# Four tiles of A ahead of stage S, the gates of D behind A, and softplus in the preamble

## The edit

The last four tiles of A (the factor `xv`) are now a section AX of their own, between C and S. Behind S come the four value tiles of D, then the eight other tiles of A, then the four gate tiles of D as section DS. ScalarE evacuates them in the new order; the square roots of the LRU stay with the eight tiles of A. VectorE forms the product of A ahead of the product of D, where it had been part of the first merge of XB. Softplus is computed in the preamble, ahead of the low parts of x, with one fused step (add, multiply) for each term of the series where there were two.

```diff
-SECTIONS = [("B", 1, (8, 8, 8, 8)), ("C", 4, (8, 8, 8, 8)), ("S", 1, (4, 8, 4, 4)), ("D", 2, (8, 8, 8, 8)),
-            ("A", 3, (8, 8, 8, 8)), ("XB", 4, (8, 4, 8, 4)), ...
+SECTIONS = [("B", 1, (8, 8, 8, 8)), ("C", 4, (8, 8, 8, 8)), ("AX", 1, (8, 8, 8, 8)), ("S", 1, (4, 8, 4, 4)),
+            ("D", 1, (8, 8, 8, 8)), ("A", 2, (8, 8, 8, 8)), ("DS", 1, (8, 8, 8, 8)), ("XB", 4, (8, 4, 8, 4)), ...
-EVAC = {"B": 0, "C": 4, "D": 20, "A": 28, "XB": 40, ...
+EVAC = {"B": 0, "C": 4, "AX": 20, "D": 24, "A": 28, "DS": 36, "XB": 40, ...
 # preamble, VectorE
                 dve.wait_ge(softplus_exp, 1)
+                did(V.tensor_scalar(lru[:, 2, :], lru[:, 1, :], 2.0, None, ALU.add))
+                did(V.tensor_scalar(lru[:, 5, :], lam[:, :], -1.0, 0.0, ALU.mult, ALU.max))
+                settle()
+                did(V.reciprocal(lru[:, 2, :], lru[:, 2, :]))
+                settle()
+                did(V.tensor_tensor(lru[:, 3, :], lru[:, 1, :], lru[:, 2, :], ALU.mult))
+                settle()
+                did(V.tensor_tensor(lru[:, 4, :], lru[:, 3, :], lru[:, 3, :], ALU.mult))
+                settle()
+                did(V.tensor_scalar(lru[:, 2, :], lru[:, 4, :], 2.0 / 17, None, ALU.mult))
+                for k in (15, 13, 11, 9, 7, 5, 3):
+                    settle()
+                    did(V.scalar_tensor_tensor(lru[:, 2, :], lru[:, 2, :], 2.0 / k, lru[:, 4, :], ALU.add, ALU.mult))
+                settle()
+                did(V.scalar_tensor_tensor(lru[:, 2, :], lru[:, 2, :], 2.0, lru[:, 3, :], ALU.add, ALU.mult))
+                settle()
+                did(V.tensor_tensor(lru[:, 5, :], lru[:, 5, :], lru[:, 2, :], ALU.add))
+                settle()
+                V.tensor_scalar(lru_scale[:, 0, :], lru[:, 5, :], -LRU_C, None, ALU.mult)
+                V.tensor_scalar(lru_scale[:, 1, :], lru[:, 5, :], LRU_C, None, ALU.mult).then_inc(softplus_done, 1)
+                dve.wait_ge(softplus_done, 1)
 # loads
+                    for s in range(RING):
+                        load("AX", 0, s, w_in[layer, 36 + s])
                     load("S", 0, 0, w_pool[layer])
...
-                    with sp.Fori(0, 5) as g:
-                        for s in range(RING):
-                            load("D", g, s, w_in[layer, 4 * g + (20 + s)])
+                    for s in range(RING):
+                        load("D", 0, s, w_in[layer, 20 + s])
+                    with sp.Fori(0, 2) as g:
+                        for s in range(RING):
+                            load("A", g, s, w_in[layer, 4 * g + (28 + s)])
+                    for s in range(RING):
+                        load("DS", 0, s, w_in[layer, 24 + s])
 # ScalarE
+                    for s in range(RING):
+                        step("AX", 0, s, ua[:, 2 * CA + s, :], following=WIDTH["S"][:2])
...
-                    for s in range(RING):
-                        step("D", 1, s, d_gate[:, s, :], ACT.Sigmoid)
-                    for g in range(3):
+                    for g in range(2):
                         for s in range(RING):
...
+                    for s in range(RING):
+                        step("DS", 0, s, d_gate[:, s, :], ACT.Sigmoid, following=WIDTH["XB"][:2])
 # VectorE, first layer
-                    if layer == 0:
-                        did(V.tensor_scalar(lru[:, 2, :], lru[:, 1, :], 2.0, None, ALU.add))
...
-                        for k in (13, 11, 9, 7, 5, 3, 1):
-                            settle()
-                            did(V.tensor_tensor(lru[:, 5, :], lru[:, 5, :], lru[:, 4, :], ALU.mult))
-                            settle()
-                            did(V.tensor_scalar(lru[:, 5, :], lru[:, 5, :], 2.0 / k, None, ALU.add))
...
-                    dve.wait_ge(evacuated, EVAC["D"] + 8)
+                    gb, gc, xv = ua[:, 0:CA, :], ua[:, CA:2 * CA, :], ua[:, 2 * CA:3 * CA, :]
+                    dve.wait_ge(evacuated, EVAC["A"] + 8)
+                    did(V.tensor_tensor(prompt_of(ext["a"], "a"), gc[:, :, 0:TP], xv[:, :, 0:TP], ALU.mult))
+                    did(V.tensor_tensor(samples_of(ext["a"], "a"), by_seq_all(gc), by_seq_all(xv), ALU.mult))
+
+                    dve.wait_ge(evacuated, EVAC["DS"] + 4)
                     did(V.tensor_tensor(prompt_of(ext["d"], "d"), d_val[:, :, 0:TP], d_gate[:, :, 0:TP], ALU.mult))
...
-                    dve.wait_ge(evacuated, EVAC["A"] + 12)
...
-                        if c == 0:
-                            did(V.tensor_tensor(prompt_of(ext["a"], "a"), gc[:, :, 0:TP], xv[:, :, 0:TP], ALU.mult))
-                            did(V.tensor_tensor(samples_of(ext["a"], "a"), by_seq_all(gc), by_seq_all(xv), ALU.mult))
-                            settle()
-                        elif c == 1:
+                        if c == 1:
```

More of the change, by code:

```diff
@@ L88, in number @@
     return RING * group(name, g) + s
-EVAC = {"B": 0, "C": 4, "D": 20, "A": 28, "XB": 40, "XC": 48, "XA": 56, "DG": 64, "OUT": 72, "WQ": 80, "U": 80}
+EVAC = {"B": 0, "C": 4, "AX": 20, "D": 24, "A": 28, "DS": 36, "XB": 40, "XC": 48, "XA": 56, "DG": 64, "OUT": 72, "WQ": 80, "U": 80}
 BRANCHES = {"XB": (1, 0), "XC": (2, 1), "XA": (0, 2), "DG": (3, 3)}
@@ L645, in _ @@
                         low(0, s)
-                    full_groups(1, 4)
+                    full_groups(1, 5)
                     narrow_group("S", 0)
-                    full_groups(FIRST["D"], 5)
+                    full_groups(FIRST["D"], 4)
                     for name in ("XB", "XC", "XA", "DG", "DP"):
@@ L748, in _ @@
                             tile("C", g, s, res[s], "x")
+                    for s in range(RING):
+                        tile("AX", 0, s, res[s], "x")
                     n = 0
@@ L768, in _ @@
                                 last.then_inc(*((extra_done, 1) if k < 3 else (half_done, count)))
+                    for s in range(RING):
+                        tile("D", 0, s, res[s], "x")
                     with pe.Fori(0, 2) as g:
                         for s in range(RING):
-                            tile("D", g, s, res[s], "x")
-                    with pe.Fori(0, 3) as g:
-                        for s in range(RING):
                             tile("A", g, s, res[s], "x")
+                    for s in range(RING):
+                        tile("DS", 0, s, res[s], "x")
                     def branch_pairs(name, src, g):
@@ L1006, in _ @@
                         for s in range(RING):
-                            step("C", 2 + g, s, yg[:, 4 * g + s, :], ACT.Gelu_apprx_tanh,
-                                 following=(8, 8) if g == 0 else WIDTH["S"][:2])
+                            step("C", 2 + g, s, yg[:, 4 * g + s, :], ACT.Gelu_apprx_tanh)
+                    for s in range(RING):
+                        step("AX", 0, s, ua[:, 2 * CA + s, :], following=WIDTH["S"][:2])
                     n = 0
@@ L1047, in _ @@
                     tanh_of(CC - 2)
-                    for s in range(RING):
-                        step("D", 1, s, d_gate[:, s, :], ACT.Sigmoid)
-                    for g in range(3):
-                        for s in range(RING):
[L1052 to L1058, removed]
+                    for g in range(2):
+                        for s in range(RING):
+                            step("A", g, s, ua[:, 4 * g + s, :])
+                            c = 4 * g + s
+                            act.wait_ge(lru_ratio, CC)
+                            if c > 1:
+                                act.wait_ge(scanned, c - 1)
+                            A(bank[5 + c % 2 * 2][:, 0:T], rg[:, c, :], ACT.Sqrt).then_inc(lru_root, 1)
+                    for s in range(RING):
+                        step("DS", 0, s, d_gate[:, s, :], ACT.Sigmoid, following=WIDTH["XB"][:2])
                     def gate_of(name, g, s, c, following=(8, 8)):
@@ L1329, in _ @@
                                 scaled_out(s)
-                    if layer == 0:
-                        did(V.tensor_scalar(lru[:, 2, :], lru[:, 1, :], 2.0, None, ALU.add))
-                        settle()
-                        did(V.reciprocal(lru[:, 2, :], lru[:, 2, :]))
-                        settle()
-                        did(V.tensor_tensor(lru[:, 3, :], lru[:, 1, :], lru[:, 2, :], ALU.mult))
-                        settle()
-                        did(V.tensor_tensor(lru[:, 4, :], lru[:, 3, :], lru[:, 3, :], ALU.mult))
-                        settle()
-                        did(V.tensor_scalar(lru[:, 5, :], lru[:, 4, :], 2.0 / 17, 2.0 / 15, ALU.mult, ALU.add))
-                        for k in (13, 11, 9, 7, 5, 3, 1):
-                            settle()
-                            did(V.tensor_tensor(lru[:, 5, :], lru[:, 5, :], lru[:, 4, :], ALU.mult))
-                            settle()
-                            did(V.tensor_scalar(lru[:, 5, :], lru[:, 5, :], 2.0 / k, None, ALU.add))
[L1345 to L1352, removed]
                     dve.wait_ge(padded, 1)
@@ L1467, in merge @@
                                 settle()
```

(10 more changed lines are left out.)

## The program it belongs to

```python
u = xn @ W_in            # columns: A 12 tiles of 128, B 4, C 16, D 8, gates 32
# A: y = B * conv3(C * x)
# B: trailing means of 2, 4, 8, 16 tokens, minus the token, per-group linear
# C: gelu(W_y x) * RG-LRU(conv4(W_x x)):
r  = sigmoid(xconv @ w_a + b_a); ig = sigmoid(xconv @ w_i + b_i)
log_a = -8.0 * r * softplus(-lam)
a = exp(log_a); bx = sqrt(-expm1(2 * log_a)) * (ig * xconv)
h_t = a_t * h_(t-1) + bx_t
# D: z = val * sigmoid(gate); LayerNorm(conv31(z)) -> swish
x += W_out(sum_k sigmoid(u_gate_k + b_k) * (mixer_k(u_k) @ P_k))
x += PEER(RMSNorm(x))
```

## The kernel as it stood

| | before |
|---|---|
| median of 3 runs (range) | 2455.98 us (2450.59 to 2456.01) |
| the profiled execution, its time and its span | 2461.97 us, 2460.1 us |
| TensorE busy | 2385.7 us, 97% |
| VectorE busy | 1841.4 us, 75% |
| ScalarE busy | 1411.0 us, 57% |
| GpSimd busy | 1442.6 us, 59% |
| 45 to 60 us: TensorE busy, matmuls | 15.00 us, 116 |
| 90 to 105 us: TensorE busy, matmuls, granted clock | 3.66 us, 15, 0.50 |
| 105 to 120 us: TensorE busy, matmuls, granted clock | 13.40 us, 94, 0.94 |

### Profiler output for the unedited kernel

The page is one execution under the profiler, slowest core; times in us unless marked ns, Lnnn a source line. Parts: engine busy times, 40 slices in busy tenths (PEclk is TensorE's granted clock), DMA queues, the critical chain, the costliest instruction groups (busy, mean ns, idle before and its releaser), DMA issues. The chain is left out here.

```text
span 2460.1 us, 57213 instructions
## 1 busy us (share of the span) xinstructions
PE 2385.7 (97%) x19398; PEld 2373.3 (96%) x19398; DVE 1841.4 (75%) x4040; ACT 1411.0 (57%) x3007; POOL 1442.6 (59%) x1144
## 2 busy tenths in 40 slices
PE   7799999999999999999998999999999999999998
PEld 7799999999999999999988999999999999999997
DVE  7768645798888877676685884649978898777765
ACT  5575465455666655555557645645566666555554
POOL 6588777799877721110076887779987777111100
PEclk9899999999999999999999999999999999999999
DMA  5355655456665577776553565545566666777753
GB/s 184 102 159 179 177 167 174 156 187 193 217 205 205 193 269 247 251 248 203 182 158 124 162 176 179 183 146 171 186 208 205 207 205 220 257 247 258 244 183 122
DMA packets 144231, 475.66 MB, mean 193 GB/s; under 512 B 22144, under 2 KB 26496, under 8 KB 143488
## 3 DMA queue, kind: packets, MB, share of 16 engines
q1 hardware_dynamic: 125264, 403.83, 50.9%
q0 software_dynamic: 18432, 67.12, 8.4%
q10 hardware_dynamic: 432, 3.54, 0.4%
HBM read 468.20 MB, written 6.22 MB: 193 GB/s over the span
## 5 line engine op out<-in xcount | busy, mean ns | idle before, releaser
L625 POOL TENSOR_TENSOR w_low<-raw,w_high 128x512 fp32r<-128x512 f32 x990 | 1300.7, 1332 | 327.1 <-ACT w_high L962 214.9
L962 ACT ACTIVATE w_high<-raw 128x512 fp32r<-128x512 f32 x1234 | 774.7, 633 | 786.4 <-PE bank L736 430.0
L705 PE MATMUL bank<-xn_high,w_high 128*128 128x256 f32 (+1 forms) x3136 | 815.1, 290 | 7.6 <-DVEq L1815 3.1
L706 PE MATMUL bank<-xn_low,w_high 128*128 128x256 f32 (+1 forms) x3136 | 802.6, 285 | 0.0
L705 PEld LDWEIGHTS bank<-xn_high,w_high 128*128 128x128 f32 x3136 | 591.6, 189 | 11.0 <-issue 6.0
L706 PEld LDWEIGHTS bank<-xn_low,w_high 128*128 128x128 f32 x3136 | 591.3, 189 | 0.2
L1841 DVE TENSOR_TENSOR w_low<-raw,w_high 128x512 fp32r<-128x512 f32 x512 | 356.1, 697 | 215.3 <-ACT w_high L962 206.7
L705 PE MATMUL bank<-c_hi,w_high 128*128 128x256 f32 x1984 | 490.1, 280 | 3.7 <-ACT w_high L962 3.7
L706 PE MATMUL bank<-c_lo,w_high 128*128 128x256 f32 x1984 | 490.0, 280 | 0.0
L705 PEld LDWEIGHTS bank<-c_hi,w_high 128*128 128x128 f32 x1984 | 374.0, 188 | 4.1 <-ACT w_high L962 4.1
L706 PEld LDWEIGHTS bank<-c_lo,w_high 128*128 128x128 f32 x1984 | 373.9, 188 | 0.0
(11 more groups left out here) (316 smaller groups left out, 3557.3 us busy)
## 6 DMA issues: line engine op xcount, KB each, us to landing
raw<-w_u SPq DMA_DIRECT2D x256, 512.0 KB, 3.7
raw<-w_v SPq DMA_DIRECT2D x256, 512.0 KB, 3.6
raw<-w_in_t SPq DMA_DIRECT2D x136, 512.0 KB, 3.6
raw<-w_q SPq DMA_DIRECT2D x32, 512.0 KB, 3.6
raw<-w_ab SPq DMA_DIRECT2D x32, 256.0 KB, 3.0
raw<-w_c SPq DMA_DIRECT2D x16, 512.0 KB, 3.8
raw<-w_out_t SPq DMA_DIRECT2D x16, 512.0 KB, 4.0
raw<-w_first SPq DMA_DIRECT2D x8, 512.0 KB, 4.2
```

The lines of the kernel that those rows point to most:

```text
L625: nc.gpsimd.tensor_tensor(w_low[slot][:, :, :], raw[s][:, 4 * half:4 * half + 4, :], w_high[slot][:, :, :].bitcast(F32), ALU.subtract)\
L705: nc.tensor.matmul(out, high, moving[0], start=start, stop=False)
L706: nc.tensor.matmul(out, high, moving[1], start=False, stop=False)
L962: A(w_high[2 * (s % 2) + half][:, :, :], raw[s][:, 4 * half:4 * half + 4, :], ACT.Copy)\
```

## Expected

TensorE, busy 97% of the span, was taken to set the time. Gaps closed 22.9 us, plus clock 2, minus preamble 1, minus late D product 1.5, gives 22.4 us off 2455.98: 2433.6 us, range 2428 to 2442.

## Measured

The edit saved 0.97% of the run time.

The changed kernel takes 2431.81 us in the median of four runs (2426.17 to 2435.96), beside 2455.99 us (2450.59 to 2458.30) for the kernel before: the ratio is 0.9903, 95% interval 0.9883 to 0.9924, so 24.2 us (1.0%) faster. The profiled execution of the changed kernel is the slowest of its four runs, and that of the kernel before lies above all four of its own.

A forecast was written before the change was run, and what follows sets the result against it.

The forecast's parts named there:

- Four tiles of A cover the second layer's gap, and with softplus moved the first layer's too: Door of S: 12.4 us of tiles exceed 6.7 us; with softplus's 16.9 us they cover 16.2 us; 22.9 us gained.
- Softplus gives VectorE 16.9 us in the first layer: VectorE before first-layer pooling: softplus held it from 35.53 to 52.46 us; moved ahead, it gives back 16.9 us.
- The clock behind the gaps, 2 us: First matmuls after the gaps before S run at half the clock; closing the gaps saves 2 us for both layers.
- The preamble, 1 us: Softplus chain in VectorE's preamble: some 15 dependent steps of about 0.2 us, partly in 3.66 us idle; charged 1 us.
- the fear of 1.2 us per step: Softplus in the preamble: contention with GpSimd stretches steps to 1.2 us each, so the start slips by 14 us.
- The late product of D, 0.5 to 1 us in each layer, charged at 1.5 us: Before XB: D's product and first five taps, 12.55 us, begin later, against 12.5 us TensorE can run ahead; charged 1.5 us.
- The strongest way to the other side: D taps hold XB 12.55 us in both layers and preamble slips 14 us: about 2470 us; slower by over 0.3%, chance 0.02.

## Review

### Why the prediction was right

The forecast was 2433.6 us, range 2428 to 2442; the time is 2431.81 us. The main cause of the gain is that TensorE no longer stands at the door of stage S, where it needs two results of VectorE: it waited 16.2 us there in the first layer and 6.7 us in the second, and waits for neither result now. That is 22.9 us, beside 24.2 us gained. It is the sum of one execution: with softplus moved alone the second of these gaps measured 3.5 us instead of 6.7, with the same code in that layer. The gain is 1.8 us more than the 22.4 us forecast; the two charges that were too large, below, make up 2.2 us.

**Four tiles of A cover the second layer's gap, and with softplus moved the first layer's too.** Right. Four full tiles were put at 12.4 us of work, more than the 6.7 us of the second layer. TensorE now reaches S 8.0 us after VectorE has its first result there. With softplus put back where it had been, and so the tiles alone, the kernel is already 20.6 us faster than before (2437.83 beside 2458.40 us), with one gap of 6.9 us left in the first layer.

**Softplus gives VectorE 16.9 us in the first layer.** Right: pooling begins 16.5 us sooner, and TensorE finds the first result of VectorE ready for 11.3 us. But this is not 16.9 us of time. Softplus moved alone brings 14.0 us, and beside the tiles only some 3 us: the full change is at a ratio of 0.9903 to the kernel before and the tiles alone at 0.9915, a difference within their intervals. In the traces the tiles alone are 5.6 us behind the full change at the seventh merge of XB in the first layer, so what softplus brings beside the tiles is known only as some 3 to 6 us. Both parts shorten one gap, and a gap can be closed only once. The prediction had this right by asking whether 12.4 + 16.9 covers 16.2 and not adding what each would give.

**The clock behind the gaps, 2 us.** Right in size, by two errors that cancel. The estimate took the granted clock of 0.94 in the 15 us from 105 us on, and left out the stretch just before, in which TensorE was busy for 3.66 us at 0.50. After the 16.18 and the 6.72 us gap the matmuls started 0.24 us apart (1.2 GHz), and now 0.13 us. Some 22 matmuls in the first layer and 15 in the second started so, which cost about 2.4 and 1.6 us. But from the first matmul of S to the first value tile of D read out is only 1.07 us less in each layer, because TensorE, at its full clock, now waits 1.7 us for ScalarE within S, where before it waited 0.4 and 1.1 us. The prediction had no such wait.

**The preamble, 1 us.** Oversized. The first low part of x starts at 7.08 instead of 6.42 us, and the first sum of squares at 14.92 instead of 14.64: 0.3 us. Steps on 16 columns start 0.21 us apart there. Until 8.81 us GpSimd does only small operations or none, so the fear of 1.2 us per step did not come true.

**The late product of D, 0.5 to 1 us in each layer, charged at 1.5 us.** Oversized: it costs nothing, TensorE is busy for the whole of 150 to 240 us, in which XB lies. The product and the first taps took 10.88 us (162.61 to 173.49) and not the 12.55 us of before, because the product itself took 1.72 us (1.44 + 0.28) instead of 3.38 us (2.00 + 1.38). With 12.5 us of work that TensorE can do ahead of the first merge, there was no stall; the margin is under 2 us. The strongest way to the other side, XB held for these taps in both layers, had its length right but not the work that runs beside it.

**What the prediction did not price, and got for nothing.** It took the order of D and A as a small cost, for VectorE's product of D, and did not ask when the last scan of the LRU ends, for which XB waits. That this chain cost nothing was luck in the forecast. It is the other half of the change: with the gates of D left in front of A, and the rest of the change in place, TensorE stands 5.9 and 5.4 us at XB and the kernel takes 2451.39 us, only 7.0 us faster than the kernel before. The square roots of the LRU go out with A's eight tiles, and the scans take 3.13 us each; four tiles taken from between S and XB let TensorE arrive before the last scan, unless A starts four tiles sooner. In the full change the last scan's low part ends at 157.6 us, while the gates of D, which run behind A, are still being multiplied, and TensorE reaches XB 4.4 us later, at 161.96 us.

Of the 25.9 us between the two profiled executions 2.4 lie in the first layer behind XB, in code that is the same; the five profiled executions differ by 4.5 us there.

### What to carry to other kernels

When the engine that sets the time waits for a result, look for work of its own that needs nothing from that result and stands behind it, and put as much of it ahead as the longest of the gaps. Then check the next door: what was taken away from there was cover for another chain, and the order of what remains decides whether that chain still ends in time. Where two changes shorten one gap, their gains do not add: reckon both arrivals, and price only the difference.

### What the runs showed of the hardware

**Small VectorE operations take up to nearly eight times as long beside GpSimd.** In the first layer of the kernel before, a softplus step on 16 columns took 0.16 to 0.25 us or 0.92 to 1.30 us. Two of VectorE's lines and two of GpSimd's, in their timelines in the kernel before:

```profile
46.60 1.16 DVE L1342 TENSOR_TENSOR lru<-lru 128x16 f32<-128x16 f32 x1
47.80 0.17 DVE L1344 TENSOR_SCALAR lru<-lru 128x16 f32<-128x16 f32 x1
...
46.45 1.28 POOL L625 TENSOR_TENSOR w_low<-raw,w_high 128x512 fp32r<-128x512 f32 x1 [0.34 <-ACT w_high L962]
...
47.98 1.29 POOL L625 TENSOR_TENSOR w_low<-raw,w_high 128x512 fp32r<-128x512 f32 x1 [0.25 <-ACT w_high L962]
```

The step that starts at 46.60 us ends at 47.76, where GpSimd's operation ends (46.45 + 1.28 = 47.73); the next one, in GpSimd's pause, takes 0.17 us. The whole chain, 24 steps, took 16.9 us in the layer; the new form with 17 steps took 3.3 us in the preamble. The Trainium skill, page "SBUF — State Buffer", section "SBUF: two separate sides", says that a VectorE operation with two inputs in SBUF and a GpSimd operation that reads SBUF compete for a shared pair of ports, which goes to the one that starts first for its whole instruction while the other blocks. This trace agrees, at 1.16 us for a step of 0.17.

This also goes some way to explain why the gap of the second layer was 6.7 us in the kernel before and 3.5 us with softplus moved alone, with the same code there: a chain of small steps catches more or fewer of GpSimd's operations. The pooling of the second layer began 21.2 and 21.1 us after the first sum of squares and took 33.2 us in the one and 28.1 us in the other. One of its small steps, in the timelines of VectorE in the kernel before and, behind the dots, with softplus moved alone:

```profile
1263.34 1.32 DVE L1373 TENSOR_TENSOR p_b<-win,first_cnt 128x16 f32<-128x16 f32 x1
...
1245.91 0.17 DVE L1371 TENSOR_TENSOR p_b<-win,first_cnt 128x16 f32<-128x16 f32 x1
```

No run isolated what sets how many of them meet.

**Behind a gap of about 3 us the clock falls in one case and not in the other.** With softplus moved alone, the gaps before S were 3.47 us in the second layer and 2.85 us in the first. Behind the longer one the matmuls start 0.13 to 0.14 us apart, at full clock. Behind the shorter one they do so for 1.3 us, and from 90.22 to 93.57 us they start 0.24 us apart, at half the clock (granted clock 0.56 from 90 to 92 us). From the timelines of TensorE in that kernel, second layer and first:

```profile
1293.48 0.37 PE L713 MATMUL bank<-pb_high,w_high 128*128 128x288 f32 x1 [3.47 <-issue]
1293.69 0.29 PE L714 MATMUL bank<-pb_low,w_high 128*128 128x288 f32 x1
1293.82 0.30 PE L715 MATMUL bank<-pb_high,w_low 128*128 128x288 f32 x1
...
88.96 0.38 PE L713 MATMUL bank<-pb_high,w_high 128*128 128x288 f32 x1 [2.85 <-issue]
89.17 0.29 PE L714 MATMUL bank<-pb_low,w_high 128*128 128x288 f32 x1
...
90.45 0.44 PE L714 MATMUL bank<-pb_low,w_high 128*128 128x288 f32 x1
90.69 0.44 PE L715 MATMUL bank<-pb_high,w_low 128*128 128x288 f32 x1
```

The same waits can have both outcomes: in four of the five kernels the granted clock is 0.50 from 36 to 38 us, behind three waits of 0.2 to 0.7 us; with softplus put back alone the waits are the same and the clock is 1.00. The gaps of 5.39, 5.86, 6.72, 6.94 and 16.18 us were all followed by matmuls 0.24 us apart. So each of the five long gaps cost its length and in addition some 1.5 to 2.6 us at half the clock. For the shorter ones the length alone does not tell, in these traces, whether they cost more than that.
